# Conv and latent-attention decoder step on one core: token rows from two queues, first weights held, products of ones around the first turns

**Trace summary.** How to read it: one execution, slowest core, us unless ns; L and a number is a source line. 1 busy time by engine, 2 the same in 40 slices (tenths; PEclk the granted TensorE clock), 3 DMA queues, 4 the chain that set the end, 5 groups by cost and what they waited for, 6 DMA issues and landing times.

```text
span 1838.4 us, 27225 instructions
## 1 busy us (share of the span) xinstructions
PE 1756.2 (96%) x9554; PEld 1485.0 (81%) x9554; DVE 1408.4 (77%) x1543; ACT 1105.4 (60%) x1154; POOL 110.1 (6%) x184
## 2 busy tenths in 40 slices
PE   6999999999988999999999999989999999999897
PEld 5988899998957888857787877768788888888785
DVE  4998655447565665668888898889988888888897
ACT  4545533336354445257877777677777777777675
POOL 0000000000103441020000000001100000000200
PEclk9999999999989999989999999999999999999999
DMA  8662454443212441059999999999999999999993
GB/s 231 191 239 75 123 155 151 149 126 131 65 51 64 129 120 51 2 215 328 334 353 340 358 337 357 334 359 389 378 397 372 365 395 368 382 377 360 396 378 124
DMA packets 229086, 461.75 MB, mean 251 GB/s; under 512 B 16293, under 2 KB 121412, under 8 KB 228977
## 3 DMA queue, kind: packets, MB, share of 16 engines
q1 hardware_dynamic: 217502, 434.94, 66.5%
q10 hardware_dynamic: 5475, 16.90, 2.4%
q0 software_dynamic: 6016, 8.69, 1.7%
HBM read 441.39 MB, written 18.76 MB: 250 GB/s over the span
## 4 chain that ended last, share of the span: by engine, by line
PE 80%; DVE 9%; ACT 4%; issue 3%; DMA 2%; POOL 0%; SPq 0%; POOLq 0%; ACTq 0%; DVEq 0%
PE ps L2693 9%; PE ps L2695 9%; PE ps L2694 9%; PE ps L2084 7%; PE ps L2086 7%; PE ps L2085 6%; PE ps L2572 4%; PE ps L2573 4%; PE ps L2456 3%; PE ps L2159 3%; PE ps L2567 2%; PE ps L2568 2%; PE ps L2569 2%; DVE w_lo L1925 2%; PE ps L2425 2%
## 5 line engine op out<-in xcount | busy, mean ns | idle before, releaser
L1916 DVE TENSOR_TENSOR w_lo<-raw,w_hi 128x2048 fp32r<-128x2048 f32 x210 | 484.6, 2317 | 68.9 <-ACT w_hi L1223 68.1
L1223 ACT ACTIVATE w_hi<-raw 128x2048 fp32r<-128x2048 f32 x210 | 403.0, 1920 | 164.3 <-PE ps L2695 147.7
L1925 DVE TENSOR_TENSOR w_lo<-raw,f_hi 128x2048 fp32r<-128x2048 f32 x126 | 283.2, 2283 | 22.2 <-PE ps L2573 16.8
L1232 ACT ACTIVATE f_hi<-raw 128x2048 fp32r<-128x2048 f32 x126 | 238.0, 1914 | 72.8 <-PE ps L2573 43.7
L2693 PE MATMUL ps<-w_hi,g_hi 128*128 128x512 f32 x560 | 221.0, 395 | 7.0 <-DVE w_lo L1916 7.0
L2695 PE MATMUL ps<-w_hi,g_lo 128*128 128x512 f32 x560 | 218.9, 391 | 0.0
L2694 PE MATMUL ps<-w_lo,g_hi 128*128 128x512 f32 x560 | 218.8, 391 | 0.0
L2084 PE MATMUL ps<-x_hi,w_hi 128*128 128x304 f32 x672 | 209.0, 311 | 5.5 <-DVE w_lo L1361 3.3
L2086 PE MATMUL ps<-x_lo,w_hi 128*128 128x304 f32 x672 | 203.8, 303 | 0.0
L2085 PE MATMUL ps<-x_hi,w_lo 128*128 128x304 f32 x672 | 202.9, 302 | 0.0
L1361 DVE TENSOR_TENSOR w_lo<-raw,w_hi 128x2048 fp32r<-128x2048 f32 (+4 forms) x129 | 135.5, 1096 | 61.0 <-ACT w_hi L948 60.8
(11 more groups left out here) (467 smaller groups left out, 3168.7 us busy)
## 6 DMA issues: line engine op xcount, KB each, us to landing
raw<-in_moe_w_gu SPq DMA_DIRECT2D x224, 1024.0 KB, 6.9
raw<-in_moe_w_down SPq DMA_DIRECT2D x112, 1024.0 KB, 6.8
raw<-in_ffn_w_gu SPq DMA_DIRECT2D x44, 512.0 KB, 4.7
kvn<-in_cache_ckv SPq DMA_DIRECT2D x128, 128.0 KB, 2.4
raw<-in_conv_w_in SPq DMA_DIRECT2D x16, 512.0 KB, 9.9
raw<-in_ffn_w_down SPq DMA_DIRECT2D x16, 512.0 KB, 4.6
rows_in<-zrow ACTq DMA_DIRECT2D x13, 512.0 KB, 5.0
raw<-in_conv_w_out SPq DMA_DIRECT2D x8, 512.0 KB, 6.7
```

The costliest lines, as they stand in the source:

```text
L1223: nc.scalar.activation(w_hi[:, u % SPLIT], raw[:, u % RAW], ACT.Copy).then_inc(hi_done, 1)
L1232: nc.scalar.activation(first_hi(k), first_raw(k), ACT.Copy).then_inc(hi_done, 1)
L1916: V.tensor_tensor(w_lo[:, u % SPLIT], raw[:, u % RAW], w_hi[:, u % SPLIT].bitcast(F32), ALU.subtract).then_inc(lo_done, 1)
L1925: V.tensor_tensor(w_lo[:, (U_MOE + k) % SPLIT], first_raw(k), first_hi(k).bitcast(F32), ALU.subtract).then_inc(lo_done, 1)
```

**Timings so far.**

- median of 3 runs: 1834.91 us (1834.26 to 1839.96)
- span of the profiled execution: 1838.4 us
- mean granted TensorE clock: 0.986
- PE busy: 1756.2 us (96%)
- DVE busy: 1408.4 us (77%)
- ACT busy: 1105.4 us (60%)
- chain that ended last: PE 80%, DVE 9%, ACT 4%, issue 3%, DMA 2%

**Computes.**

```
xp = concatenate([meta, x_prompt], axis=1)          # 16 + 256 rows of 1024
xs = x_sample                                       # 8 x 4 rows of 1024
for i in range(2):
    if i == 0:   mp, ms = conv_mixer(xp), conv_mixer(xs)   # h = x @ w_in + b_in; u = h[:1024] * sigmoid(h[1024:])
    ...                                                    # 31-tap depthwise conv, layer norm, silu, @ w_out
    else:        mp, ms = latent attention of xp and of xs (with a paged cache of 2048)
    x = layer_norm(ALPHA * x + m)
    x = layer_norm(ALPHA * x + f(x))                # f: dense SwiGLU (i = 0), top-2-of-8 experts (i = 1)
```

**Modification.** SyncE issues only the two large loads of prompt rows; the meta rows, the last prompt rows and the sample rows are issued by ScalarE, ahead of its tap and vector rows. SyncE then waits until all five loads have landed before it issues weight unit 0. TensorE does three fp32 products of ones with ones (512 columns, into bank 0, read by nothing) before it waits for the token rows, and four more behind the turn of the vector rows, ahead of the product of unit 0. The wait for the constants (consts_made, set by GpSimd's fills) moves ahead of the wait for the tokens.

```diff
     @block.sync
     def _(sp):
-        xt = [(xtok[0:N_META, 0], meta_tokens), (xtok[N_META:P, 0], x_prompt[0, 0:P - N_META]),
-              (xtok[:, 1], x_prompt[0, P - N_META:2 * P - N_META]),
-              (xtok[0:QT, 2], x_prompt[0, 2 * P - N_META:SEQ]),
-              (xtok[QT:TAIL, 2], x_sample.rearrange("b t d -> (b t) d"))]
-        for o, i in xt:
-            sp.dma_start(o, i).then_inc(x_ld, 16)
+        sp.dma_start(xtok[N_META:P, 0], x_prompt[0, 0:P - N_META]).then_inc(x_ld, 16)
+        sp.dma_start(xtok[:, 1], x_prompt[0, P - N_META:2 * P - N_META]).then_inc(x_ld, 16)
...
+        sp.wait_ge(x_ld, 5 * 16)
         load(0)
         load(1)
...
     def _(act):
...
+        act.dma_start(xtok[0:N_META, 0], meta_tokens).then_inc(x_ld, 16)
+        act.dma_start(xtok[0:QT, 2], x_prompt[0, 2 * P - N_META:SEQ]).then_inc(x_ld, 16)
+        act.dma_start(xtok[QT:TAIL, 2], x_sample.rearrange("b t d -> (b t) d")).then_inc(x_ld, 16)
         act.dma_start(tap_rows, conv_w_dw[0]).then_inc(tap_ld, 16)
...
     def _(pe):
...
+        def warm(n):
+            for _ in range(n):
+                nc.tensor.matmul(ps[:, 0, :], ones[:], ones[:].unsqueeze(1).broadcast_to([P, 4, P]), start=True, stop=True, skip_group_check=True)
+        pe.wait_ge(consts_made, 8)
+        warm(3)
         pe.wait_ge(x_ld, 5 * 16)
-        pe.wait_ge(consts_made, 8)
         for c in range(DC):
...
         nc.tensor.transpose(ps[:, 2, 0:VEC_ROWS], vrow[0:VEC_ROWS], ident[0:VEC_ROWS, 0:VEC_ROWS]).then_inc(vec_turned, 1)
+        warm(4)
```

**After the run.** Run time stayed within half a per cent, down by 0.33%.

The changed kernel takes 1832.47 us, the median of nine runs (1828.81 to 1834.87), against 1836.58 us for the kernel before in nine runs beside it (1834.26 to 1841.13). The ratio is 0.9967 with a 95% interval of 0.9954 to 0.998, that is 6.1 us faster (1836.58 x 0.0033), and between 3.7 and 8.4 us. The two medians lie 4.1 us apart, inside that interval.

What follows compares the result with a forecast made beforehand. In the first 36 us the prediction took the chain of waits through the token rows, not TensorE, as the bound. Its terms, 6.3 + 2.1 - 1.5 = 6.9 us faster, gave 1828 us, range 1823 to 1834.

Steps and rivals of the forecast that it cites:

- The token rows land 6.3 us earlier: At the start, all five token loads land at about 8.5 us instead of 14.8, no longer sharing transfers with weight loads.
- The held weights cost 1.5 us: Weight loads start some 5 us later; first unit, history rows and second unit each come a little late, 1.5 us off.
- The pace gives 2.1 us: Nineteen early conv products at the slow pace cost 2.1 us; products of ones raise TensorE's clock earlier, saving most of it.
- the old gap of 3.3 us: TensorE's wait for the split weights, behind the turns; four products of ones, 3 to 3.4 us together, would about fill it.
- The lead reaches the end: From the first conv product TensorE works almost without a gap, so time won ahead of it should reach the end.
- The way to no gain: First unit split only at 26 us, then history rows and second unit stall TensorE by several us, giving 1837 us.

**Why the prediction was right in its sum and wrong in its reason.**

**The main cause.** The change makes the kernel 6.1 us faster (ratio 0.9967, 0.9954 to 0.998) mainly because the meta rows, the last prompt rows and the sample rows now stand ahead of the tap rows in ScalarE's queue. The load of the 31 tap rows is carried by a single transfer engine. The token loads are spread over all sixteen, that one included, so they are complete only when it has moved its share. With all token loads in SyncE's queue and the tap rows first in ScalarE's, that engine takes turns between the two, and the others stand idle. With all five token loads issued by SyncE again, and still the hold (SyncE's wait for the token rows ahead of the first weight load), no weight load was under way; the sixteen engines stood at 0.06 to 0.07 of their time from 9 to 13 us, and the sample rows landed at 13.45 us. With the order alone reversed in the changed kernel, tap rows first, they landed at 13.69 us instead of 8.02 and the kernel took 1836.48 us, ratio 1.0 (0.9988 to 1.0013). With the tap rows alone put behind the token rows in the kernel before, they landed at 10.5 us instead of 14.8. Of the early landing 4.7 us are left at the first conv product, and the faster pace of unit 0, the product of the first weight unit, makes them 6.8.

**The token rows land 6.3 us earlier (forecast): 6.8 us, for another reason.** The prediction said that the rows no longer share their transfers with the weight loads, and that two queues issue them. That step failed as the main reason. With the hold taken out of the changed kernel the weights were in flight again, and the rows still landed at 9.4 us, so in these traces the hold is worth 1.4 of the 6.8 us; that kernel took 1832.29 us, ratio 0.9986 (0.9973 to 0.9998). And two queues with the tap rows in front landed them at 13.69 us. The load to look at was that of the tap rows on the other queue. That the size came out near the forecast is luck. The Trainium skill, "DMA: Bandwidth & Descriptors", section "Why a DMA increments its semaphore by 16 and not by 1", says that a load runs on the largest number of engines up to 16 that divides the outer sizes of both its sides; 31 tap rows then leave one engine, and 32 sample rows sixteen. The trace agrees for both. Between 10 and 12 us in the changed kernel the seven packets of ScalarE's queue, tap rows of 4 KB, take 6.4% of sixteen engines, the share of one. With all token loads in SyncE's queue, that queue has 384 packets up to 14 us in the trace: the 304 token rows and sixteen packets of 4 bytes for each of the five loads.

The same page's section "Issuing engines are not separate DMA queues" says that loads from several engines interleave on the same sixteen transfer engines and that issuing from more of them saves only issue time. The trace agrees: two queues with the tap rows in front landed the sample rows no earlier (13.69 us) than one queue did with the hold (13.45 us).

**The held weights cost 1.5 us (forecast): the wait came, and was larger, but not from the hold.** The first unit is there at 17.69 us; ScalarE is ready at 13.8 us and waits 3.9 us. The waiting eats the 2.5 us by which the turns became faster (4.67 us instead of 7.16), which the prediction had not counted, and part of the early landing: of 6.8 us, 4.7 are left at the first conv product. So 2.1 us are lost where 1.5 were forecast, and that these are near each other is luck, as the two missing terms nearly cancel. The cause failed: without the hold SyncE issued the weights 6 us earlier, and they came no sooner (18.55 us), so that ScalarE still waited 2.4 us. What else delays the first unit was not tried. One comparison points at the tap rows again: with these in front of the token rows their load is over before the weights are issued at 13.71 us, and ScalarE begins on the first unit, without a wait for it, 7.6 us later, against 9.7 us in the changed kernel, whose tap rows are under way until 13.4 us.

**The pace gives 2.1 us (forecast): right in size.** Unit 0 takes 6.8 us instead of 8.9. Without the products of ones, and all else as changed, it took 8.4 us and the kernel 1832.64 us, ratio 0.9982 (0.9969 to 0.9994). But the four products behind the turns do not fit the old gap of 3.3 us at 3 to 3.4 us, as was said: they take 5.3 us, because the granted clock is at 0.50 for about 3.4 us of it (and four products of 0.7 us would have made 2.8, not 3 us). They cost nothing here only because the weights are later still (TensorE waits another 0.99 us behind them). In the kernel before with the ones alone, they pushed the first conv product from 26.65 to 27.67 us, and the ratio was 0.9992 (0.9978 to 1.0007).

**The lead reaches the end (forecast): right.** It is 6.8 us at the turns of the history rows, 6.5 us at the dense layer's down projection near 340 us, and 6.1 us in the runs.

**The way to no gain** (first unit split at 26 us after 3.3 us of issue, then history rows and second unit late) did not come: the two loads of the unit were issued in 1.0 us, it was split at 21.9 us, and the history turns followed unit 0 without a wait.

**What to carry to other kernels.**

Look at the transfer engines' share while a landing is awaited: 0.06 means that one of sixteen carries what is left. A load that one engine carries alone, such as the tap rows here, then delays also the loads that are spread over all engines, from either queue, as that engine has a share of them. Order such loads by when they are needed, across both queues, before holding back large ones. Work that only keeps TensorE's clock up is free exactly as long as something else is later still.

**What was not expected of the hardware.**

- A load of 31 rows of 4 KB ran on one engine. Its packets and those of the other queue took turns there, at about 25 GB/s together, while fifteen engines stood idle for 4 us.
- Holding the weight loads for 6 us did not make the first unit later: it was split from 17.69 us on with the hold and from 18.55 us on without it. What the first unit waits for then was not tried; the tap rows on the shared engine are a likely cause.
- The granted clock reads 1.00 in the kernel before from 20 to 30 us, while its conv products, 304 columns each, come 0.25 us apart, which is 1.2 GHz; they come 0.14 us apart from 31.7 us on. A window of the kernel before (the window, its length, the busy time of PE, PEld, DVE, ACT and POOL, the granted clock, the transfer engines' share, GB/s):

```profile
28.00:30.00 2.00, 2.00 (x10) 2.00 (x9) 1.43 (x1) 0.00 (x0) 0.00 (x0) 1.00 0.96 353
```

The first record of the clock in that trace is at 31.46 us. Ahead of it the spacing of the products tells the level and the column does not.
